# Inverting the 8x8 diagonal blocks as a product (1+C)(1+C^2)(1+C^4) instead of two doubling levels

### What is the reference?

```python
def chunk_gated_delta_rule(q, k, v, beta, g):
    ...
    a_strict = jnp.where(strict, jnp.einsum("bhncd,bhnsd->bhncs", k_beta, kc) * decay, 0.0)
    m = a_strict + jnp.eye(CHUNK, dtype=a_strict.dtype)
    rhs = jnp.concatenate([v_beta, k_beta * jnp.exp(g_cum)[..., None]], axis=-1)
    sol = lax.linalg.triangular_solve(m, rhs, left_side=True, lower=True, unit_diagonal=True)
    ...
```

### Which lines change?

Levels 1 and 2 (four bursts, Z and U each twice) make way for three bursts called N. With C the strictly triangular part of the negated 8x8 diagonal blocks, N1 computes C^2, N2 computes with one stationary operand C^4 and C^2 (1+C) side by side (64 columns for each matmul, two banks), and N3 computes (1+C^4) times (1+C)(1+C^2). VectorE adds the unit to C right after each packing; behind N2 it adds the unit to C^4 and 1+C to C^2 (1+C), two additions each. Levels 3 to 6 stay as they are; the masks of levels 1 and 2 go and one for C comes, and GpSimd fills one tile with zero and two instead of four with the unit. As many quarters of the weight products stand between the bursts as before (two after each N; two and one at each of the two levels before), and the second to fourth part of x are loaded again after N1, N2 and N3 in place of Z1, U1 and Z2.

```diff
     piece(3)
-    for l in range(1, LEVELS):
+    for i in range(1, 4):
+        plan.append(("N", i))
+        if i == 1:
+            plan.extend([("dV", 0), ("dV", 1), ("vB", 0), ("vB", 1)])
+        if i == 2:
+            plan.append(("dzw", 0))
+        piece(2)
+    for l in range(BASE, LEVELS):
         plan.append(("Z", l))
-        if l == 1:
-            plan.extend([("dV", 0), ("dV", 1), ("vB", 0), ("vB", 1)])
         if l in (3, 5):
             plan.extend([("dV", (l + 1) // 2), ("vB", (l + 1) // 2)])
-        if 2 <= l <= 5:
+        if l <= 5:
             plan.append(("dzw", l - 2))
-        piece(2 if l < 3 else 1)
+        piece(1)
         plan.append(("U", l))
         piece(1)
     piece(len(pieces))
...
+        elif kind == "N":
+            for b in range(2 if s[1] == 2 else 1):
+                take((*s, b))
...
-                            wait_full(sp, (("Z", 1, 0), ("U", 1, 0), ("Z", 2, 0))[t - 1])
+                            wait_full(sp, (("N", 1, 0), ("N", 2, 1), ("N", 3, 0))[t - 1])
...
+                elif kind == "N":
+
+                    if a[0] == 1:
+                        pe.wait_ge(packed, 3)
+                        wait_bank(pe, (*s, 0))
+                        for m in range(NT * DH):
+                            for d in diagonal:
+                                ins = nc.tensor.matmul(at_bank((*s, 0))[d, m * B32:(m + 1) * B32], tpk[d, m, :],
+                                                       zc[d, 0, m, :], start=True, stop=True)
+                        ins.then_inc(full((*s, 0)), 1)
+                    elif a[0] == 2:
+                        wait_out(pe, ("N", 1, 0))
+                        pe.wait_ge(one_added, 3)
+                        pe.wait_ge(t_ready, 1)
+                        for b in range(2):
+                            wait_bank(pe, (*s, b))
+                            for m in range(8 * b, 8 * b + 8):
+                                dst = at_bank((*s, b))[:, m % 8 * 64:(m % 8 + 1) * 64]
+                                for d in diagonal:
+                                    ins = nc.tensor.matmul(dst[d, :].rearrange("p (x n) -> p x n", x=2), tpk[d, m, :],
+                                                           zc[d, 0:2, m, :], start=True, stop=True)
+                            ins.then_inc(full((*s, b)), 1)
+                    else:
+                        for b in range(2):
+                            wait_out(pe, ("N", 2, b))
+                        pe.wait_ge(t_ready, 2)
+                        wait_bank(pe, (*s, 0))
+                        for m in range(NT * DH):
+                            for d in diagonal:
+                                ins = nc.tensor.matmul(at_bank((*s, 0))[d, m * B32:(m + 1) * B32], tpk[d, m, :],
+                                                       upk[d, m, :], start=True, stop=True)
+                        ins.then_inc(full((*s, 0)), 1)
                 elif kind == "Z":
 
                     l = a[0]
-                    if l == 1:
-                        pe.wait_ge(packed, 3)
+                    if l == BASE:
+                        wait_out(pe, ("N", 3, 0))
                     elif l < LEVELS - 1:
                         wait_out(pe, ("U", l - 1, 0))
...
+                elif kind == "N" and a[0] != 2:
+                    if a[0] == 1:
+                        act.wait_ge(one_added, 3)
+                    copy_out((*s, 0), zc[:, 0, :, :] if a[0] == 1 else upk, src=by(at_bank((*s, 0))[:, :], B32))
...
                     link(nc.vector.copy_predicated(tpk[:, m, :], level_mask[:, 0, :].unsqueeze(1).to_broadcast(
                         [P, (c1 - c0) * DH, B32]), corner[:, m, :]))
-                    nc.vector.transpose(upk[:, m, :].rearrange("p m n -> p (m n)"),
+                    nc.vector.transpose(zc[:, 0, m, :].rearrange("p m n -> p (m n)"),
                                         tpk[:, m, :].rearrange("p m n -> p (m n)")).then_inc(packed, 1)
+                    dve.wait_ge(packed, nth[s] + 1)
+                    nc.vector.tensor_tensor(zc[:, 1, m, :], zc[:, 0, m, :], ident32.unsqueeze(1).to_broadcast(
+                        [P, (c1 - c0) * DH, B32]), ALU.add).then_inc(one_added, 1)
+                elif kind == "N":
+                    if a[0] == 2:
+                        one = ident32.unsqueeze(1).to_broadcast([P, 8, B32])
+                        both = [at_bank((*s, b))[:, :].rearrange("p (m x n) -> p m x n", x=2, n=B32) for b in range(2)]
+                        for b in range(2):
+                            wait_full(dve, (*s, b))
+                            link(nc.vector.tensor_tensor(zc[:, 0, 8 * b:8 * b + 8, :], both[b][:, :, 0, :], one,
+                                                         ALU.add))
+                        nc.vector.transpose(flat(tpk), flat(zc[:, 0, :, :])).then_inc(t_ready, 1)
+                        dve.wait_ge(one_added, 3)
+                        for b in range(2):
+                            m = slice(8 * b, 8 * b + 8)
+                            nc.vector.tensor_tensor(upk[:, m, :], both[b][:, :, 1, :], zc[:, 1, m, :],
+                                                    ALU.add).then_inc(free((*s, b)), 1)
+                    else:
+                        wait_out(dve, (*s, 0))
+                        nc.vector.transpose(flat(tpk), flat(zc[:, 0, :, :] if a[0] == 1 else upk)).then_inc(t_ready, 1)
                 elif kind == "Z":
                     l = a[0]
                     if l < MASKED:
                         wait_full(dve, (*s, 0))
-                        dve.wait_ge(units_ready, 1 + l)
+                        dve.wait_ge(units_ready, l - 1)
...
-                    nc.gpsimd.tensor_copy(tpk, ident32.unsqueeze(1).to_broadcast([P, NT * DH, B32])).then_inc(
-                        units_ready, 1)
-                    for l in range(1, MASKED):
+                    nc.gpsimd.memset(tpk, 0.0).then_inc(units_ready, 1)
+                    for l in range(BASE, MASKED):
...
-              for l in range(MASKED)]
-
-    levels[0] = (r32 % 2 == 1) & (c32 == r32 - 1)
-
-    return np.concatenate([row == col, row <= col, r32 == c32, *levels], axis=1)
```

More of the change, by code:

```diff
@@ L46 @@
 MASKED = 5
+BASE = 3
 B32 = 32
+MASKS = 1 + MASKED - BASE
 GW = 512
@@ L360, in build @@
         ident, tri, ident32 = consts[:, 0:P], consts[:, P:2 * P], consts[:, 2 * P:]
-        level_mask = sb("level_mask", [P, MASKED, B32], U8)
+        level_mask = sb("level_mask", [P, MASKS, B32], U8)
         ones = sb("ones", [P, P])
@@ L379, in build @@
         z64 = arena1[0:64, 4096:5120].rearrange("p (m n) -> p m n", n=64)
-        mask_words = gate[:, 0, 0:MASKED * B32]
+        mask_words = gate[:, 0, 0:MASKS * B32]
         spot = [0]
@@ L485, in build @@
         units_ready, inv_set, t64_set = sem("units_ready"), sem("inv_set"), sem("t64_set")
+        one_added = sem("one_added")
         o_squared = sem("o_squared")
@@ L556, in by, with flat @@
             return ap.rearrange("p (m n) -> p m n", n=n)
+        def flat(ap):
+            return ap.rearrange("p m n -> p (m n)")
         block = ctx.enter_context(nc.Block())
@@ L841, in _ @@
                         wait_out(pe, ("Z", l, 0))
-                        if l > 1:
-                            pe.wait_ge(t_ready, l - 1)
+                        pe.wait_ge(t_ready, l)
                     else:
@@ L1108, in _ @@
                             wait_out(act, (*s, 0))
-                            act.wait_ge(units_ready, 6)
+                            act.wait_ge(units_ready, 4)
                             for d in reversed(diagonal):
@@ L1411, in _ @@
                         wait_full(dve, (*s, 0))
-                        dve.wait_ge(units_ready, 1 + l)
+                        dve.wait_ge(units_ready, l - 1)
                         nc.vector.copy_predicated(zc[:, l - 1, :, :],
-                                                  level_mask[:, l, :].unsqueeze(1).to_broadcast([P, NT * DH, B32]),
+                                                  level_mask[:, l - 2, :].unsqueeze(1).to_broadcast([P, NT * DH, B32]),
                                                   by(at_bank((*s, 0))[:, :], B32)).then_inc(free((*s, 0)), 1)
@@ L1429, in _ @@
                     wait_out(dve, (*s, 0))
-                    nc.vector.transpose(tpk.rearrange("p m n -> p (m n)"),
-                                        upk.rearrange("p m n -> p (m n)")).then_inc(t_ready, 1)
+                    nc.vector.transpose(flat(tpk), flat(upk)).then_inc(t_ready, 1)
                     if a[0] == MASKED - 1:
-                        dve.wait_ge(t_ready, MASKED - 1)
+                        dve.wait_ge(t_ready, MASKED)
                         for d in (diagonal[0], diagonal[1]):
@@ L1596, in constants @@
     levels = [((r32 >> (l + 1)) == (c32 >> (l + 1))) & ((r32 >> l) % 2 == 0) & ((c32 >> l) % 2 == 1)
-              for l in range(MASKED)]
-    levels[0] = (r32 % 2 == 1) & (c32 == r32 - 1)
```

(4 more changed lines are left out.)

### What does the profiler show before the change?

One profiled execution on the slowest core, in us unless ns is written; L12 is line 12 of the kernel. 1 busy time (PEld: TensorE's weight loads), 2 busy tenths in 40 slices (PEclk: granted clock), 3 DMA queues, 4 the chain that ended last, 5 costly groups with the idle time before them and its releaser, 6 DMA issues.

```text
span 389.4 us, 8012 instructions
## 1 busy us (share of the span) xinstructions
PE 372.1 (96%) x3082; PEld 297.7 (76%) x3082; DVE 246.0 (63%) x542; ACT 188.2 (48%) x370; POOL 203.6 (52%) x177
## 2 busy tenths in 40 slices
PE   8899999999999999999899999999997878999996
PEld 7589776688877777777577777888785666899875
DVE  1824344899997887999997658787862144145432
ACT  5844444744446236235834694396575123434410
POOL 2558333279098535665656676776679422202510
PEclk9999999999999999999989999999999899999999
DMA  8562411113113321121321211131125410000022
GB/s 262 193 206 68 149 56 56 54 54 108 56 55 109 87 76 56 54 57 53 100 64 55 57 54 56 54 109 55 54 56 194 138 58 3 2 2 2 27 82 108
DMA packets 17205, 30.53 MB, mean 78 GB/s; under 512 B 3416, under 2 KB 3856, under 8 KB 17168
## 3 DMA queue, kind: packets, MB, share of 16 engines
q1 hardware_dynamic: 17168, 30.02, 24.9%
HBM read 27.92 MB, written 2.10 MB: 77 GB/s over the span
## 4 chain that ended last, share of the span: by engine, by line
PE 62%; DVE 14%; issue 11%; POOL 5%; ACT 4%; DMA 2%; SPq 1%; DVEq 0%; ACTq 0%; POOLq 0%
PE bank L656 37%; PE bank L675 6%; POOL w_lo L1488 4%; DVE arena L1343 3%; PE bank L619 3%; PE bank L765 3%; PE bank L746 2%; PE bank L782 2%; DMA arena<-in_x 2%; PE bank L882 2%; PE bank L862 1%; DVE arena L1341 1%; ACT arena L945 1%; DVE arena L1250 1%; PE bank L827 1%
## 5 line engine op out<-in xcount | busy, mean ns | idle before, releaser
L1488 POOL TENSOR_TENSOR w_lo<-w_raw,w_hi 128x512 fp32r<-128x512 f32 (+1 forms) x89 | 120.8, 1378 | 72.7 <-ACT w_hi L940 72.5
L945 ACT ACTIVATE arena<-bank 128x512 f32<-128x512 f32 (+4 forms) x91 | 45.5, 538 | 82.4 <-PE bank L619 35.6
L656 PE MATMUL bank<-in_hi,w_hi 128*128 128x512 f32 (+2 forms) x168 | 66.3, 395 | 0.9 <-ACT arena L945 0.6
L656 PE MATMUL bank<-w_hi,in_hi 128*128 128x512 f32 x160 | 66.1, 413 | 1.0 <-ACT gate L945 0.4
L656 PE MATMUL bank<-in_hi,w_lo 128*128 128x512 f32 (+2 forms) x168 | 64.1, 382 | 0.0
L656 PE MATMUL bank<-in_lo,w_hi 128*128 128x512 f32 (+2 forms) x168 | 64.0, 381 | 0.1
L656 PE MATMUL bank<-w_hi,in_lo 128*128 128x512 f32 x160 | 63.0, 394 | 0.0
L656 PE MATMUL bank<-w_lo,in_hi 128*128 128x512 f32 x160 | 62.9, 393 | 0.0
L1576 POOL TENSOR_SCALAR arena<-arena,small 128x128 f32<-128x128 f32 (+3 forms) x32 | 35.1, 1109 | 48.8 <-DVE small L1326 48.8
L940 ACT ACTIVATE w_hi<-w_raw 128x1024 fp32r<-128x1024 f32 (+1 forms) x45 | 47.0, 1049 | 24.8 <-PE bank L656 20.7
L1343 DVE SCALAR_TENSOR_TENSOR arena<-arena,cols 128x512 f32<-128x512 f32 x36 | 41.9, 1164 | 1.3
(11 more groups left out here) (180 smaller groups left out, 561.4 us busy)
## 6 DMA issues: line engine op xcount, KB each, us to landing
w_raw<-in_w_in SPq DMA_DIRECT2D x36, 512.0 KB, 3.6
arena<-in_x SPq DMA_DIRECT2D x8, 512.0 KB, 5.1
w_raw<-in_w_out SPq DMA_DIRECT2D x8, 512.0 KB, 3.7
out<-arena SPq DMA_DIRECT2D x8, 256.0 KB, 2.0
w_raw<-in_w_in SPq DMA_DIRECT2D x1, 288.0 KB, 6.7
consts<-constants SPq DMA_DIRECT2D x1, 144.0 KB, 4.5
gate<-constants SPq DMA_DIRECT2D x1, 80.0 KB, 5.9
dnw<-in_dn_norm_w SPq DMA_DIRECT2D x1, 64.0 KB, 5.4
```

The lines of the kernel that those rows point to most:

```text
L656: ins = nc.tensor.matmul(dst, a, b, start=(k == k_tiles(name)[0] and m == 0), stop=(k == k_tiles(name)[-1] and m == 2))
L945: nc.scalar.activation(dst, at_bank(key)[:, :] if src is None else src, func, **kw).then_inc(free(key), 1)
L1488: nc.gpsimd.tensor_tensor(w_lo[:, u % SPLIT_RING, c], w_raw[:, u % RAW_RING, c], w_hi[:, u % SPLIT_RING, c].bitcast(F32), ALU.subtract).th ...
```

### What were the times without the change?

| | before |
|---|---|
| time, median of 3 runs (lowest to highest) | 391.31 us (388.79 to 392.37) |
| profiled execution: its own time, its span | 391.15 us, 389.4 us |
| TensorE matmul busy | 372.1 us (96%) |
| VectorE, ScalarE, GpSimd busy | 246.0 us (63%), 188.2 us (48%), 203.6 us (52%) |
| share of TensorE in the chain that ended last | 62% |
| mean granted TensorE clock | 0.99 |

### What was predicted before the run?

TensorE was taken to set the end where the change acts: additions +0.85 us and bursts -0.5 us gave about +0.3 us, instruction supply -2 us, sum -1.7 us, so 389.6 us, range 387.0 to 392.3.

### Did it help?

Faster: a run takes 0.89% less time than it did.

| | before | after |
|---|---|---|
| time, median of 22 runs (lowest to highest) | 391.36 us (388.79 to 392.65) | 387.74 us (386.07 to 392.36) |
| profiled execution: its own time, its span | 391.15 us, 389.4 us | 388.46 us, 386.7 us |
| TensorE matmul busy | 372.1 us | 369.8 us |
| VectorE, GpSimd busy | 246.0, 203.6 us | 248.9, 202.2 us |
| instructions | 8012 | 7761 |

The ratio is 0.9911, 95% interval 0.9893 to 0.9929: 3.5 us faster (2.8 to 4.2). One disturbed run of the kernel after (392.36 us) is left out of the ratio.

A forecast was written before the change was run, and what follows sets the result against it.

The forecast's parts named there:

- how much of the stop would go: At the second Z burst and the two quarters after it: the change would save 2 us of 4.6 us.
- the 4.6 us of stop and slow clock: Second Z burst still for 3.06 us, next two quarters 4.36 instead of 2.77 us; read as TensorE's instructions coming late.
- the instructions taken out: In TensorE's stream: 128 matmul records and as many weight loads fewer, part of the reason for the 2 us.
- the less dense middle burst: The middle burst, with 64 columns, becomes less dense; the other part of the reason for the 2 us.
- the quarters stay: Around the changed bursts the weight quarters remain, six of them.
- The additions at the packings: +0.85 us: First two VectorE additions, 0.41 and 0.31 us plus a little hand-over, lengthen TensorE's waits; the third is off the path.
- The bursts: 5.0 to 4.5 us: Three of four bursts stay in number, the middle one taking about 2.0 us; -0.5 us in all.
- The additions behind the burst: VectorE additions after N2 take some 2.1 us, less than the 2.77 us of two quarters.
- The slower side: Stall stays whole, hits N3, and N2 additions come late: +1.5 us on top of 0.3, about 393.1 us.
- Within 1%: Kernel time changes by no more than 1% either way; chance 0.82.

### Why was the prediction nearly right, and where it was off?

The forecast was 389.6 us from 391.3, and the kernel took 387.74 us (ratio 0.9911, 0.9893 to 0.9929): the direction and the place were right, the gain was twice as large as forecast, 3.5 us against 1.7.

**The main cause.** TensorE's instructions come in blocks, and the second Z burst before reached the end of one sooner than the next was there: it stood 3.06 us with nothing that released it, and went on 1.2 us after a 16 KB transfer on the instruction queue was done. The clock then fell to 0.50, so that two quarters of the weight products took 4.36 us. After, the same kind of place lies in the third burst, with a longer (64 column) burst and two quarters behind the place before it in place of one: the stop is 1.45 us, the clock stays at 1.00 and the quarters take 2.97 us. That is 1.61 + 1.39 = 3.0 us of the 3.56 us that the stretch from the first burst to level 3 gains in the profile. With the reload of x cut to a sixteenth the kernel before took 388.0 us, its stop 1.44 us and no fall of the clock; the kernel after, cut likewise, took 385.31 us with no stop there at all. So part of the stop is the traffic of x, which puts off the start of the instruction transfer from 1.8 to 3.7 us after the place before was passed, and part the pace of the bursts: TensorE needs 2.9 us from one place to the next before and 4.5 after.

**The step that was off: how much of the stop would go.** The prediction named the 4.6 us of stop and slow clock, read them as instructions coming late, and gave the change 2 us of them. It was 3.0. It expected the gain from the instructions taken out and from the less dense middle burst. The second is borne out: the 64 columns lengthen the way to the place, and so does a further quarter. The prediction said that the quarters stay; their number does, but two now lie before the place where one did. The share of each was not tried apart in the new kernel. The first stays open: with the first N burst issued twice, 256 instructions more, the kernel took 389.06 us, 0.4 to 1.3 us more (by the ratios or the medians) for 1.25 us of work, but its profile shows 2.28 us more from the first burst to level 3. And moving a quarter ahead of the second Z burst in the kernel before shortened that stop to 2.17 us and won nothing (391.68 us, ratio 0.9980), as the next place then stood 3.18 us.

**The additions at the packings: +0.85 us.** Against the kernel before, the first burst came 0.69 us later, near the forecast, but by two errors that offset each other. With the three additions made once behind the last packing the kernel took 385.70 us, about 2.4 us less, and came to its first burst 1.51 us sooner. The two additions ahead of the burst cost about twice the 0.72 us that their rows show, since the first pushes VectorE's next products (3.46 us and not 2.34) behind the start of a GpSimd subtraction. What hid it is that the kernel without these early additions is 0.82 us faster to the first burst than the kernel before, for which the prediction had no term. GpSimd now makes fewer unit tiles and is through with them sooner, and VectorE's operations beside it took other times: two small ones 1.05 and 0.98 us before and 0.17 us each after, one product 0.41 before and 1.54 after. That the tiles are the reason was argued from the rows and not tried alone.

**The bursts: 5.0 to 4.5 us.** The burst of 64 columns took 1.92 us in the chain against 2.0 forecast. The forecast took its 0.0625 us a record for a full-height matmul, but the row it read, of level 6, is of 64x64 squares one after another; that a quarter of it fits the four 32x32 squares side by side (15.0 ns a record) was luck in part. The additions behind the burst ended at 301.77 us, within the two quarters. With the reload of x cut in both, the stretch differs by 2.12 us, 1.44 of it the stop, 0.68 the rest: near the 0.5 forecast.

**The slower side,** a whole stop in the third burst and late VectorE additions, 393.1 us, did not come: the stop there was 1.45 us, and the burst behind the additions waited for nothing else.

The range, 387.0 to 392.3, held. Within 1% had 0.82 and came: the ratio is 0.9% below one, and its interval reaches just over 1%.

**The blocks.** From stop to stop the trace counts 127 matmuls and as many weight loads, 254 instructions. The Trainium skill, page "Runtime: NRT & Kernel Launch", section "Instruction fetch mechanics", says that an engine's instructions are refilled in blocks of 16 KB, 256 instructions, by a transfer queue of its own while the current block runs, and that crossing a boundary costs little and is mostly hidden. The distance agrees, and so do the transfers of 16 KB on q8. The cost does not, in bursts as dense as these: the stops at a boundary are 0.12 to 3.18 us long in these runs, where one shows.

### What carries over to other kernels?

Where small matmuls run in bursts, look in TensorE's timeline for pauses with no releaser that stand at the same record in every run; they are places of the instruction stream, and their length is the time that the next instructions need (about 4.2 us here, 5.9 to 6.4 beside the loads of x) less the time from the last such place. The transfers of the instruction queue show it: here TensorE went on 1.2 to 1.6 us after one was done. Count a change there by what it does to that distance, and to the clock behind the pause, beside the work it removes; a heavy load under way after the last place was passed lengthens the pause, and a pause shortened at one place can come back at the next. And a small operation put on an engine shared in time with another should be priced by what it pushes back, not by its own row.

### What did the runs show of the hardware?

- The transfer of a block of TensorE's instructions took 0.9 to 1.5 us, and TensorE went on 1.2 to 1.6 us after its end. Beside the loads of x, with the transfer engines fully busy, the transfer itself was no longer (0.97 to 1.00 us), but by estimate it began 3.7 to 4.0 us after TensorE had passed the last block boundary (the kernel before, the kernel after, and before with a quarter moved) and not 1.4 to 1.8 (both kernels with the reload of x cut, and before with the loads of x later).
- A stop of 3.06 us (the kernel before), 2.17 and 3.18 us (a quarter moved) or 2.07 us (the first burst issued twice) was followed by a granted clock that fell to 0.50 or 0.54 over a stretch of 2 us (the lower level, 1.2 GHz, is 0.50); one of 1.45 us (the kernel after) or 1.21 us (the loads of x later) was not. But the stop of 2.36 us in the kernel with the loads of x later was not either (clock 1.00 from 314 to 316 us), so its length alone does not decide.
- A burst of 64-column matmuls on four 32x32 squares took 15.0 ns a record (1.92 us for 128) against 9.5 ns for 32 columns (1.22 us for 128): 1.6 times the time for twice the columns.
- Two VectorE products of 512 columns took 2.34 us when they started 0.28 us ahead of GpSimd's subtraction and 3.46 us when they started 0.18 us behind it (the kernels before and after). The Trainium skill, page "GPSIMD Engine Reference", section "Specifications", says that GpSimd's access to SBUF is shared with VectorE and that operations with two SBUF inputs contend; the rows agree, and show that the order of the starts is worth 1.1 us.
